# Decoder block on one core: attention over query tiles, both heads in a step

### What is the reference?

```python
def _forgetting_attention(q, k, v, log_f):
    B, S, H, E = q.shape
    scale = HEAD_DIM ** -0.5
    cum = jnp.cumsum(log_f, axis=1).transpose(0, 2, 1)
    outs = []
    for blk in range(S // Q_BLOCK):
        s0 = blk * Q_BLOCK
        s1 = s0 + Q_BLOCK
        logits = jnp.einsum('bqhe,bkhe->bhqk', q[:, s0:s1], k[:, :s1]).astype(jnp.float32) * scale
        logits = logits + cum[:, :, s0:s1, None] - cum[:, :, None, :s1]
        causal = np.arange(s0, s1)[:, None] >= np.arange(s1)[None, :]
        p = jax.nn.softmax(jnp.where(causal, logits, -jnp.inf), axis=-1)
        outs.append(jnp.einsum('bhqk,bkhe->bqhe', p.astype(v.dtype), v[:, :s1]))
    return jnp.concatenate(outs, axis=1)
...
# _dilated_group, for (window, dilation) of (128, 1), (512, 4), (2048, 16), four heads each
    logits = jnp.einsum('bdnqhe,bdnkhe->bdnhqk', qb, kk).astype(jnp.float32) * scale + bias
    logits = jnp.where(valid[None, None, :, None], logits, -jnp.inf)
    lse = jax.nn.logsumexp(logits, axis=-1)
    p = jnp.exp(logits - lse[..., None])
    o = jnp.einsum('bdnhqk,bdnkhe->bdnqhe', p.astype(v.dtype), vv)
...
# _mixer
    gate_a = jax.nn.sigmoid(proj[..., OFF_GATE_A:OFF_GATE_B])
    gate_b = jax.nn.sigmoid(proj[..., OFF_GATE_B:N_IN])
    merged = gate_a * (ya @ w_branch_a) + gate_b * (yd @ w_branch_b)
    return merged @ w_out
```

### Which lines change?

The loop over 16 units becomes a loop over 8 query tiles. scores(q) issues the matmuls of both heads, alternating between the heads within each of the three terms. scores(q + 1) comes first in a step, then the two heads' transposes, the gate matmuls, and the two value products, which now write the two halves of the first 128 columns of bank 4. One VectorE operation takes both heads' results out, and in a forgetting pair one reciprocal serves both heads. Dilated scores alternate between banks 0 and 1 (head 0) and 2 and 3 (head 1) from tile to tile; forgetting scores of a head keep one pair of banks. The gate matmuls are shared out over 8 steps instead of 16, and the side work of ScalarE and VectorE is placed anew. Left out of the diff: how the other gate helpers are keyed to a tile, and a few lines of side work.

```diff
--- before.py
+++ after.py
...
@@ -525,16 +525,15 @@
 
             n = 24 * GATE_GROUPS[jp]
             if jp == 0 or jp == 6:
-                ahead, first = 0, 3
+                ahead, first = 0, 2
             else:
                 ahead, first = (24, 0) if group_of_pair(jp) > 0 else (12, 0)
             here = 6 if ahead == 24 else 0
             out, emitted = {-2: here, -1: ahead - here}, ahead
-            share = [0 if u < first else 3 if u == 14 and jp >= 6 else 1 for u in range(16)]
-            for u in range(16):
-                target = ahead + (n - ahead) * sum(share[:u + 1]) // sum(share)
-                out[u] = min(target - emitted, 24 - emitted % 24)
-                emitted += out[u]
+            for q in range(NT):
+                target = ahead + (n - ahead) * max(q - first + 1, 0) // (NT - first)
+                out[q] = min(target - emitted, 24 - emitted % 24)
+                emitted += out[q]
             assert emitted == n
             return out
 
...
@@ -660,10 +659,10 @@
                     half = n % 2
                     sp.dma_start(d_gate[n // 2, :, half * HALF:(half + 1) * HALF], gate_out[n % 2][:, :]).then_inc(gate_st[n % 2], 16)
 
-        def s_at(u, kw):
-
-            if kw <= HALF:
-                return bank[:, 2 * (u % 2), 0:kw]
+        def s_at(u, kw, g):
+
+            if g >= 0:
+                return bank[:, 2 * (u % 2) + u // 2 % 2, 0:kw]
             b = 2 * (u % 2)
             return bank[:, b:b + 2, :].rearrange("p b n -> p (b n)")[:, 0:kw]
 
...
@@ -859,25 +858,33 @@
                     pe.wait_ge(ln_ok, 4 * jp + n)
                 nc.tensor.matmul(bank[:, 4, :], block_ones, square[:, :], start=True, stop=True).then_inc(ss_pe, 1)
 
-            def scores(u):
-                q, a, k0, kw = units[u]
+            early = g <= 0
+
+            def scores(q):
 
                 pe.wait_ge(qkT_lo_ok, 4 * jp + (2 if g <= 0 and q < 4 else 4))
-                if u >= 2:
-                    pe.wait_ge(min_ok, 16 * jp + u - 1)
-                dst = s_at(u, kw)
-                h = slice(a * E, (a + 1) * E)
+                if g < 0 and q >= 1:
+                    pe.wait_ge(min_ok, 16 * jp + 2 * q)
+                elif q >= 2:
+                    pe.wait_ge(min_ok, 16 * jp + 2 * q - 2)
+                elif q == 1 and early:
+                    pe.wait_ge(norm_ok, 4 * jp + 4)
                 lo = fox_lo if g < 0 else dil_lo
+                _, _, k0, kw = units[2 * q]
                 for c in range(0, kw, HALF):
                     w = min(HALF, kw - c)
                     diag = g < 0 and c <= q * P < c + w
                     for n, (x, y) in enumerate(((qkT_hi, qkT_hi), (qkT_hi, lo), (lo, qkT_hi))):
-                        mm = nc.tensor.matmul(dst[:, c:c + w], x[0][h, q * P:(q + 1) * P], y[1][h, k0 + c:k0 + c + w],
-                                              start=n == 0, stop=n == 2 and not diag)
+                        for a in range(2):
+                            h = slice(a * E, (a + 1) * E)
+                            mm = nc.tensor.matmul(s_at(2 * q + a, kw, g)[:, c:c + w], x[0][h, q * P:(q + 1) * P],
+                                                  y[1][h, k0 + c:k0 + c + w], start=n == 0, stop=n == 2 and not diag)
+                            if n == 2 and g >= 0:
+                                mm.then_inc(qk_pe, 1)
                     if diag:
-                        mm = nc.tensor.matmul(dst[:, q * P:(q + 1) * P], id_bf[:, :], cm_bf[:, :],
-                                              start=False, stop=True)
-                mm.then_inc(qk_pe, 1)
+                        for a in range(2):
+                            nc.tensor.matmul(s_at(2 * q + a, kw, g)[:, q * P:(q + 1) * P], id_bf[:, :], cm_bf[:, :],
+                                             start=False, stop=True).then_inc(qk_pe, 1)
 
             def turn(u):
                 pe.wait_ge(exp_ok, 16 * jp + u + 1)
@@ -897,8 +904,8 @@
                 for n, _ in turns[u]:
                     G = gbase[jp] + n
                     pe.wait_ge((pT_act, pT_dve)[G % 2], G // 2 + 1)
-                if u or jp:
-                    pe.wait_ge(y_ok, 16 * jp + u)
+                if a == 0 and (q or jp):
+                    pe.wait_ge(y_ok, 16 * jp + 2 * q)
                 if u == 0 and g > 0 and jp % 2 == 0:
                     pe.wait_ge(val_ld, VAL_LOADS[g])
                 for b in range(kw // P):
@@ -906,13 +913,13 @@
                         v = v_fox[:, heads0 // 2, b, a * E:(a + 1) * E]
                     else:
                         v = v_dil[:, k0 // P + b, (2 * (jp % 2) + a) * E:(2 * (jp % 2) + a + 1) * E]
-                    mm = nc.tensor.matmul(bank[:, 4, 0:E], probT[u % 2][:, b, :], v,
+                    mm = nc.tensor.matmul(bank[:, 4, a * E:(a + 1) * E], probT[u % 2][:, b, :], v,
                                           start=(b == 0), stop=(b == kw // P - 1))
                 mm.then_inc(pv_pe, 1)
 
             def turn_y(n):
 
-                pe.wait_ge(y_ok, 16 * jp + (4 * n + 5 if n < 3 else 16))
+                pe.wait_ge(y_ok, 16 * jp + 4 * n + 4)
                 for i in range(2):
                     mm = nc.tensor.transpose(bank[:, 4, i * P:(i + 1) * P], y_pair[:, 2 * n + i, :], ident)
                 mm.then_inc(yT_pe, 1)
@@ -934,7 +941,6 @@
                     pe_ada_bg(pe, j)
                 pe_gate(jp, -1)
             scores(0)
-            scores(1)
             if early:
                 sum_squares(3)
                 if bg_of.get(j):
@@ -942,20 +948,21 @@
                 pe_gate(jp, -1)
             if jp == 6:
                 pe.wait_ge(mrg_ev, 2)
-            for u in range(16):
-                turn(u)
-                turned = g < 0 and u in (6, 10, 14)
+            for q in range(NT):
+                turned = g < 0 and q in (2, 4, 6)
+                first = gate_quotas[jp][q] // 2 if g < 0 and q >= 4 else 0
+                if q + 1 < NT:
+                    scores(q + 1)
+                turn(2 * q)
                 if turned:
-                    turn_y((u - 6) // 4)
-                elif u:
-                    values(u - 1)
-                if u + 2 < 16:
-                    scores(u + 2)
-                pe_gate(jp, u)
+                    turn_y(q // 2 - 1)
+                pe_gate(jp, q, first)
+                turn(2 * q + 1)
+                pe_gate(jp, q, gate_quotas[jp][q] - first)
                 if turned:
-                    pe.wait_ge(yT_ok, 4 * (jp - 6) + (u - 6) // 4 + 1)
-                    values(u - 1)
-            values(15)
+                    pe.wait_ge(yT_ok, 4 * (jp - 6) + q // 2)
+                values(2 * q)
+                values(2 * q + 1)
             if g < 0 and jp < 9:
                 turn_y(3)
 
@@ -1046,36 +1053,34 @@
             if not early:
                 exps(0)
                 exps(1)
-            for u in range(16):
-                copies(u)
-                act_gate_out(jp, u)
-                if g < 0 and u in (6, 10, 14):
-                    y_out(act, jp, (u - 6) // 4)
-                if u + 2 < 16:
-                    exps(u + 2)
-                if u == 0:
-                    act_gate_sigmoid(jp, -1)
-                if u in (2, 4, 6, 8) and j + 1 < len(jobs):
-                    act_split(act, j + 1, [u // 2 - 1])
-                act_gate_sigmoid(jp, u)
-                if jp == 9 and u in Y_EARLY:
-                    if u == 3:
+            for q in range(NT):
+                copies(2 * q)
+                if g < 0 and q in (2, 4, 6):
+                    y_out(act, jp, q // 2 - 1)
+                copies(2 * q + 1)
+                if q + 1 < NT:
+                    exps(2 * q + 2)
+                    exps(2 * q + 3)
+                act_gate_out(jp, q)
+                act_gate_sigmoid(jp, q - 1)
+                if q in (1, 2, 3, 4) and j + 1 < len(jobs):
+                    act_split(act, j + 1, [q - 1])
+                if jp == 9 and q in Y_EARLY:
+                    if q == 1:
                         act.wait_ge(mrg_ev, 2)
                         act.wait_ge(qkT_lo_ok, 40)
                         act.wait_ge(pv_pe, 144)
                         act.wait_ge(yT_ok, 4)
...
@@ -1107,7 +1112,7 @@
 
             def minimum(u):
                 q, a, k0, kw = units[u]
-                dve.wait_ge(qk_pe, 16 * jp + u + 1)
+                dve.wait_ge(qk_pe, 16 * jp + 2 * q + 2)
                 if u >= 3:
                     dve.wait_ge(turn_pe, gbase[jp] + turns[u - 3][-1][0] + 1)
                 elif u == 0:
@@ -1124,7 +1129,7 @@
                     h = 2 * (jp % 2) + a
                     add = bias2[:, h, :] if g == 2 else bias01[:, 4 * g + h, 256 - kw:256]
                     lo = rec[jp % 2][:, q, a * UW + E + 1:a * UW + E + 2]
-                nc.vector.tensor_tensor_reduce(out=prob[u % 3][:, 0:kw], in0=s_at(u, kw), in1=add,
+                nc.vector.tensor_tensor_reduce(out=prob[u % 3][:, 0:kw], in0=s_at(u, kw, g), in1=add,
```

(126 more changed lines are left out.)

### Where does the old version spend its time?

The page is one execution under the profiler, slowest core; times in us unless marked ns, Lnnn a source line. Parts: engine busy times, 40 slices in busy tenths (PEclk is TensorE's granted clock), DMA queues, the critical chain, the costliest instruction groups (busy, mean ns, idle before and its releaser), DMA issues.

```text
span 1882.0 us, 26248 instructions
## 1 busy us (share of the span) xinstructions
PE 1697.3 (90%) x8542; PEld 1367.1 (73%) x8542; DVE 1101.5 (59%) x1720; ACT 966.5 (51%) x1523; POOL 388.5 (21%) x340
## 2 busy tenths in 40 slices
PE   7789999999999899999999999289999999999960
PEld 1757786778778778778787788278778887877850
DVE  1534334343422543425256544779999999999947
ACT  2334434442543244535452212178888888888831
POOL 0054344244400000000000000013323232333305
PEclk9989999989999989999999998589999999999985
DMA  9032243325122302020015602289999999999945
GB/s 332 23 101 85 79 119 109 105 68 167 47 63 87 103 23 68 7 62 7 29 57 194 234 23 116 86 298 368 379 363 366 375 372 373 372 375 372 366 157 235
DMA packets 157172, 336.98 MB, mean 179 GB/s; under 512 B 19107, under 2 KB 79679, under 8 KB 156452
## 3 DMA queue, kind: packets, MB, share of 16 engines
q1 hardware_dynamic: 141512, 300.78, 45.1%
q0 software_dynamic: 15008, 34.94, 5.3%
q10 hardware_dynamic: 572, 0.19, 0.0%
HBM read 313.66 MB, written 38.96 MB: 187 GB/s over the span
## 4 chain that ended last, share of the span: by engine, by line
PE 62%; DMA 11%; DVE 10%; issue 8%; ACT 7%; SPq 1%; POOL 0%; DVEq 0%; ACTq 0%; POOLq 0%
PE bank L1340 15%; PE bank L675 12%; PE bank L591 9%; DMA e_raw<-in_w 8%; PE bank L696 6%; PE bank L875 5%; PE bank L909 5%; DVE e_lo L1328 3%; ACT e_hi L1322 3%; PE bank L891 2%; DMA g_raw<-in_w_branch_b 2%; PE bank L860 2%; PE bank L2081 2%; DVE xT_lo L1400 1%; PE bank L2170 1%
## 5 line engine op out<-in xcount | busy, mean ns | idle before, releaser
L1328 DVE TENSOR_TENSOR e_lo<-e_raw,e_hi 128x1024 fp32r<-128x1024 f32 x376 | 446.7, 1223 | 25.9 <-ACT e_hi L1322 24.0
L1322 ACT ACTIVATE e_hi<-e_raw 128x1024 fp32r<-128x1024 f32 x384 | 395.2, 1055 | 99.6 <-DMA e_raw<-in_w 78.0
L1340 PE MATMUL bank<-e_hi,xT_hi 128*128 128x512 f32 x512 | 208.1, 406 | 17.7 <-DVE xT_lo L1400 17.7
L1340 PE MATMUL bank<-e_hi,xT_lo 128*128 128x512 f32 x512 | 201.9, 394 | 0.0
L1340 PE MATMUL bank<-e_lo,xT_hi 128*128 128x512 f32 x512 | 201.3, 393 | 0.0
L1526 POOL COPY idx_now<-slot_tok 128x1 int32 (+1 forms) x32 | 16.4, 513 | 687.1 <-DVE slot_tok L1667 654.9
L675 PE MATMUL bank<-h_hi,qk_hi 128*128 128x512 f32 x320 | 140.4, 439 | 8.4 <-DVE qk_lo L459 8.4
L1340 PEld LDWEIGHTS bank<-e_hi,xT_hi 128*128 128x128 f32 x512 | 97.3, 190 | 49.3 <-issue 23.6
L675 PE MATMUL bank<-h_hi,qk_lo 128*128 128x512 f32 x320 | 127.1, 397 | 0.0
L675 PE MATMUL bank<-h_lo,qk_hi 128*128 128x512 f32 x320 | 127.1, 397 | 0.0
L591 PE MATMUL bank<-h_hi,gw_hi 128*128 128x512 f32 x256 | 112.3, 439 | 5.0 <-DVE gw_lo L630 2.3
(11 more groups left out here) (299 smaller groups left out, 3821.2 us busy)
## 6 DMA issues: line engine op xcount, KB each, us to landing
e_raw<-in_w SPq DMA_DIRECT2D x384, 512.0 KB, 5.6
bg_w<-in_w_ada POOLq DMA_DIRECT2D x16, 1024.0 KB, 5.7
qk_raw<-in_w_in SPq DMA_DIRECT2D x20, 512.0 KB, 8.3
ada_w<-in_w_ada SPq DMA_DIRECT2D x4, 2048.0 KB, 16.8
gw_raw<-in_w_in SPq DMA_DIRECT2D x32, 256.0 KB, 3.0
g_tmp<-d_gate SPq DMA_DIRECT2D x8, 1024.0 KB, 5.1
y_slot<-d_y SPq DMA_DIRECT2D x16, 512.0 KB, 10.4
xt<-in_x SPq DMA_DIRECT2D x4, 1024.0 KB, 18.3
```

What stands on the lines that cost most here:

```text
L1322: A.activation(e_hi[i][:, :, :], e_raw[place % 6][:, :, :], ACT.Copy).then_inc(e_hi_ok, 5 if first and i == 7 else 1)
L1328: V.tensor_tensor(e_lo[i][:, :, :], e_raw[place % 6][:, :, :], e_hi[i][:, :, :].bitcast(F32), ALU.subtract).then_inc(e_lo_ok, 1)
L1340: mm = nc.tensor.matmul(dst, lhs[a], rhs[b], start=first and n == 0, stop=last and n == 2)
```

### How fast was the old version?

| | before |
|---|---|
| median of 3 runs, us | 1881.65 (1873.35 to 1883.62) |
| time of the profiled execution, us | 1885.45 |
| its span, us | 1882.0 |
| mean granted TensorE clock | 0.946 |
| TensorE (PE) busy | 1697.3 us, 90% |
| VectorE (DVE) busy | 1101.5 us, 59% |
| ScalarE (ACT) busy | 966.5 us, 51% |
| GpSimd (POOL) busy | 388.5 us, 21% |

### What happened to the run time?

Faster: a run takes 3.6% less time than it did.

| | before | after |
|---|---|---|
| median, us | 1879.87 (1873.35 to 1883.62, 4 runs) | 1810.71 (1808.82 to 1812.71, 4 runs) |
| ratio, 95% interval | | 0.9636 (0.9604 to 0.9667) |
| span of the profiled execution, us | 1882.0 | 1810.4 |
| mean granted TensorE clock | 0.946 | 0.947 |

A forecast was written before the change was run, and what follows sets the result against it. TensorE was taken to bound the attention loops. Savings of 26 us (forgetting scores), 16 less 2 (dilated scores) and 16 (switching) made 56; less 12 given back, 44 us, so 1838 us, range 1822 to 1862.

The forecast's parts named there:

- TensorE bounds the loops: Attention loops: TensorE busy 49.51 of 50 us in a forgetting pair, so work leaving its stream shortens the time nearly one for one.
- The overlap, 40 us: Score matmuls of two neighbouring heads start together: 26 us saved in four forgetting pairs, 16 less 2 in six dilated.
- Fewer switches, 16 us: TensorE's stream in the attention loops: each visit to the scores costs about 0.2 us; 80 fewer save 16 us.
- The give-back, 12 us: Steps with small key ranges: one value bank and two-head steps leave the score-to-transpose chain less slack, losing 12 us.
- The strongest way to the other side: Attention loops: wide score matmuls do not overlap, 80 steps wait 2 us each; about 2010 us; chance of slower 0.04.

### Why was the prediction wrong in size and right in direction?

**The main cause.** In the attention loops TensorE is the limit, and the change halves what the score matmuls take of its stream, the time from one matmul's start to the next one's. The two heads of a pair lie on partitions 0 to 63 and 64 to 127; once their score matmuls are neighbours they run side by side. Over the ten loops the scores take 59.4 us of the stream in place of 117.1. With both heads reading the same 64 partitions (the odd heads' scores are then those of the even ones), and number, shapes and order left as changed, they took 103.1 us and the kernel 1848.7 us. So 43.7 us of the 57.7 are the overlap. The other 14.0 us are the halved number of visits to the scores, each of which breaks the stream of 128-row matmuls, less the 2 us that the kernel before had saved with 18 pairs of score matmuls that started together (0.11 us each). The whole gain is 69 us (1879.87 to 1810.71 us, ratio 0.9636, 0.9604 to 0.9667).

The Trainium skill says this in TensorEngine Tiling (Array Packing), Key Properties: tiles of the array load weights and multiply in parallel, and a change of tiling mode drains the engine. The trace of the changed kernel agrees on the first: the two heads' 64-row matmuls start 3 to 4 ns apart. On the second it agrees as far as it goes, with a gap and no view of the drain itself: from the last 512-column score matmul to the 128-row mask matmul behind it 0.33 us pass (808.89 to 809.22), while from a 512-column gate matmul to a value product, both of 128 rows, it is the steady 0.23 us (804.23 to 804.46). In the kernel before, too, 0.20 us pass from a 128-column score matmul to a 128-row gate matmul, against 0.11 us between two score terms.

**TensorE bounds the loops: right.** It was busy 47.06 of 47.60 us in a full-clock forgetting pair after and 56.43 of 57.30 before, and the time fell with its stream. VectorE is 26.9 us less busy after the change (1101.5 to 1074.6 us). With a result operation and a reciprocal for each head put back it was busy 1085.1 us, and the kernel took 1811.79 us (1809.15 to 1814.11), no more than without. The other 16 us were not tried.

**The overlap, 40 us: right.** It was put at 26 us in the forgetting and 14 us in the dilated pairs, from matmuls of 128 columns that started in twos at the start of a dilated pair, and from 0.24 us for a 512-column matmul alone. Counted as it was there, with 2 us off for the dilated matmuls that were paired before, 41.7 us were measured. In a full-clock forgetting pair 6.5 us for the overlap and 1.6 us for switching were put down, 8.1 in all; measured 8.0 (16.14 to 8.10), of which 6.6 went back with both heads on the same rows (14.7).

**Fewer switches, 16 us: right for the scores, and incomplete.** It was put at 0.2 us for each of 80 visits to the scores that fall away. Counted the same way 16.0 us were measured, the 14.0 and the 2 us that went the other way. But the prediction read the 0.34 us behind the first gate matmul as a cost of coming from the scores. It is there as well behind 128-row transposes (0.32 us, 810.14 to 810.46): it belongs to the start of a run of a kind. So a term was left out, at nothing and without a reason: the other kinds, too, now stand in fewer and longer runs. Over the ten loops the runs of transposes go from 160 to 100, of value products from 160 to 80, of gate matmuls from 158 to 96. In the same full-clock pair the transposes of the probabilities fell by 0.8 us, value products, the transposes of finished tiles, gate and idle time by 0.2 to 0.3 us each, 1.7 us net beside the 8.0 of the scores. Over all loops transposes, value products and gate matmuls take 3.3, 2.4 and 3.2 us less; part of the gate's difference goes with where the low clock fell. Nearly the same came with both heads on the same rows, so it does not hang on the overlap; longer runs as its cause are read from these counts, and no run changed them alone.

**The give-back, 12 us: the step that failed.** The prediction took off 12 us because the chain score, minimum, exponential, transpose would have less slack with a step of two heads. It did not come. TensorE's idle time in the loops went from 22.5 to 23.9 us, and its wait for exponentials from 4.0 down to 2.3 us. The order of the step is why: the scores of the next tile stand ahead of this tile's transposes, gate matmuls and value products, 2 us or more of other work, and VectorE takes the first of the next minima before the copies. With the scores put behind the value products, and the minima behind the copies and the result, TensorE waited 114.7 us for exponentials and the kernel took 2008.8 us; how much each of the two orders does was not separated. So the danger was real in kind, but in an order that this kernel does not have; counting the work behind each score against the chain, step by step, would have shown it. A new wait of some 10 us did come elsewhere, for the split gate weights (2.3 to 12.2 us), where VectorE's split took 1.2 to 3.6 us in place of its median of 0.68 while GpSimd was at work; other waits shrank by nearly as much.

**The strongest way to the other side.** It supposed that 512-column matmuls do not overlap and that each step waits 2 us, for about 2010 us. Neither half happened. The order with the scores last shows that the price of the second half was no exaggeration. (The 32 us that it sets against the waits are 30 by the prediction's own 16 and 14; nothing hangs on it.)

**The sum.** Between the two profiled executions lie 71.6 us: 57.7 in the scores (56 forecast, switching included), 9.0 in the other kinds of matmul, 1.4 lost in idle time where 12 had been taken off, and 6.1 outside the loops, of which the 4.0 behind them lie within what runs of one kernel differ by. By the medians it is 69 us. The range ended at 1822 us, 11 us above the result. Two steps of the prediction put it there. Without the give-back beyond the 1.4 us that were measured the sum would have been 54.6 us and the time 1827 us, still inside the range; the 9.0 us of the longer runs, which had no term, and the 6.1 us outside the loops bring it below.

### What carries over to other kernels?

Where a matmul contracts over 64 rows, count what stands next to it: neighbours on the other half of the partitions cost nothing more, 0.23 us for two of 512 columns. A wait that is feared from a coarser step has to be counted against the work that the new order puts behind its start; here that is the difference between 2.3 and 114.7 us. When TensorE is the limit, work saved on VectorE need not be a gain: here 10.5 us of it, put back, cost nothing that could be measured.

### What did the runs show of the hardware beyond that?

The neighbourhood is enough, alternation is not needed. With the three score matmuls of head 0 ahead of the three of head 1 in the program, head 1's first still started 10 ns after head 0's first, and ahead of head 0's second by 0.33 us (812.104 against 812.431); the kernel took 1807.4 us (1805.7 to 1811.0). The Trainium skill says in TensorE: Matmul & The Clock Gate, section The mechanism, that matmuls start and end strictly in program order; for matmuls on different halves of the partitions this run shows otherwise, and the measurement decides.

A wait of TensorE can be paid for twice. With the scores last, the loops grew by 203 us. Of these 117 were idle time, some 17 more the last matmul ahead of each wait, which nothing followed, and some 65 matmuls at the lower of the two clock levels (1.2 in place of 2.4 GHz). The time at that level, from the first loop to the last, rose from 54.6 to 222.7 us, and in a pair where TensorE was busy 60.65 of 75.80 us the granted clock was 0.80, where it is 1.00 in the changed kernel with TensorE busy 47.06 of 47.60 us.

An operation of VectorE can be stretched while GpSimd works. The split of the gate weights, median 0.68 us, took 2.82 to 2.85 us in five places where an operation of GpSimd over 128 x 1,024 elements ran beside it, and 1.2 us beside one over 256 elements. In the whole trace of the changed kernel eight of these 32 splits took over 1.2 us, all of them beside such work of GpSimd, and the 24 without it took under 0.70 us. TensorE waited 1.7 to 3.1 us behind five of these. That GpSimd is the cause is read from the times falling together, and was not tried by a run.
